# Two transformer blocks on one core: all heads of the first block inside the input projection and w_out, w_out in two column halves

### Which function is being tuned?

```python
mod = silu(c) @ w_ada + b_ada                       # 2048 x 12288: six parts of 2048
h = rmsnorm(x, g_pre_attn) * (1 + sc_a) + sh_a
qa, ka, va, qb, kb, vb = split(h @ w_in, 6)         # 2048 x 6144
oa = dilated_mixture_attention(rope(qa) * s, rope(ka), va)  # 8 heads "A" of 128
oa = rmsnorm(oa, g_out_a)                           # per head
ob = differential_attention(rope(qb) * s, rope(kb), vb, lam)  # 8 heads "B", two maps each
ob = rmsnorm(ob, g_subln_b) * 0.2                   # per head
x = x + gt_a * rmsnorm(concat(oa, ob) @ w_out, g_post_attn)
h = rmsnorm(x, g_pre_ffn) * (1 + sc_f) + sh_f       # then gate, up, down of 5632
```

### Which lines change?

All six units run inside the streams of w_in and w_out. Starts become 36, 47, 58, 69 (B) and 80, 91 (A0, A1), all on banks 4 to 7; A1 ends at step 5 of w_out (step 101). The slots of w_in come in another order, so that the first four A heads' q, k and v are there first. Rope works on 1024 columns at a time: B at 26, 27, 33, 34, A at 66, 67, 89, 90, with buffers of its own (`rope`, 8 KB). The count goes into the mask as a logarithm, so ACT's accumulator holds the denominator. For B units the weights aren't multiplied by reciprocals: map 1 is added to map 0 with one factor per row. The norm of a head is worked from its unscaled output: ACT squares it in PSUM (step 9), POOL makes one factor per head and row from squares and reciprocals (`head_factors`, five operations), and the output copy (step 10) multiplies by it. The gains are columns now and are applied when the transposed mix is split in hi and lo (`mix_hi`, `mix_lo`). The whole mix is kept split, so w_out can be cut in two column halves (16 tiles each, B heads first). The first half is squared at steps 17 and 18 and multiplied by the gate row at 19 and 20 of w_out. The ada products of parts 2 to 4 stand one a step from 15 to 122 save in 15 steps that are busy with rope or units, and two in the last three of these. The ada sums stand between the groups of a tile or between tiles. Two small loads and the dilated mask join POOL's early queue; its scratch is 8 KB.

The core of the diff (`ada_sums` in quarters, units' dictionaries, and names are left out; in order: constants, tiles, ada steps, starts, then POOL, TensorE twice, ACT, and VectorE three times):

```diff
-    dilated = np.where(count > 0, 0, NEG).astype(np.float32)
+    dilated = np.where(count > 0, np.log(np.maximum(count, 1)) * 128 ** 0.5, NEG).astype(np.float32)
...
-    WIN_C = [3072, 3584, 4096, 4608, 5120, 5632, 0, 512, 1024, 1536, 2048, 2560]
+    WIN_C = [3072, 3584, 4096, 4608, 5120, 5632, 0, 1024, 2048, 512, 1536, 2560]
...
-    N_WO = row_tiles(a["w_out"][0], KD)
+    MIX_ORDER = [*range(8, 16), *range(8)]
+    N_WO = len(weights)
+    for half in range(2):
+        for kt in MIX_ORDER:
+            weights.append((a["w_out"][0][kt * P:(kt + 1) * P, half * TILE:(half + 1) * TILE], 0))
...
-    for i, n in enumerate([*range(31, 48), *range(48, 60, 2), *range(60, 69)]):
-        ada_at[n].append(64 + i)
-    for i in range(26):
-        ada_at[73 + i * 3 // 2].append(96 + i)
-    ADA_BETWEEN = list(range(122, 128))
+    BUSY = (26, 27, 33, 34, 66, 67, 82, 85, 88, 89, 94, 98, 99, 104, 105)
+    free = [t for t in range(15, 123) if t not in BUSY]
+    for i in range(96):
+        ada_at[N_IN + free[min(i, len(free) - 1 - (95 - i) // 2)]].append(64 + i)
...
-    B_STARTS = (45, 58, 69, 80)
+    STARTS = {"B0": 36, "B1": 47, "B2": 58, "B3": 69, "A0": 80, "A1": 91}
+    V_SLOT = {"B0": 4, "B1": 4, "B2": 5, "B3": 5, "A0": 8, "A1": 11}
+    MIX_AT = {"B0": (81, 2), "B1": (84, 2), "A0": (93, 0), "A1": (104, 4)}
...
+        def head_factors(u):
+            f, r = sq2[:, root_slots(u)], rden[u["par"]][:, 0:8:2] if u["diff"] else rden[u["par"]][:, :]
+            G.wait_ge(*s_pr.at(u["name"], 1))
+            own(G.tensor_tensor(f, r, r, ALU.mult))
+            G.wait_ge(*s_sqs.at(u["name"]))
+            own(G.tensor_tensor(f, f, sq[:, root_slots(u)], ALU.mult))
+            own(G.tensor_scalar(f, f, 1.0 / P, EPS, ALU.mult, ALU.add))
+            own(G.tensor_tensor(f, f, mhalf[:, 0:4 if u["diff"] else 8], ALU.pow))
+            G.tensor_tensor(f, f, r, ALU.mult).then_inc(*s_rsq.next(u["name"]))
...
+        def block_unit(name, t):
+            if t == STARTS[name]:
+                if name == "B0":
+                    T.wait_ge(*s_rope.at("Bk", 1))
+                    T.wait_ge(*s_post.at("in", 3))
+                else:
+                    T.wait_ge(*(s_oa if BEFORE[name][0] == "B" else s_ov).at(BEFORE[name], 1))
+                if name[0] == "A":
+                    T.wait_ge(*s_rope.at(name, 1))
+            if t == STARTS[name] + 8:
+                T.wait_ge(*s_post.at("in", V_SLOT[name]))
+            unit_step(U[name], t - STARTS[name])
...
+        for v in range(28):
+            n, idx = N_WO + v, v % 16
...
+            if v == 0:
+                out_tile(n, (0,), True, False)
+                T.wait_ge(*s_post.at("in", 11))
+                out_tile(n, (1,), True, False).then_inc(*s_mm.next(n))
+            else:
+                out_tile(n, range(MT), idx == 0, idx == 15).then_inc(*s_mm.next(n))
+            block_unit("A1", 96 + v)
+            if 96 + v == MIX_AT["A1"][0]:
+                mix_transposes("A1")
+            if v == 9:
+                ada_sums(3, 6)
...
+            if v == 27:
+                T.wait_ge(*s_sqs.at("y_attn", 0, 0))
+                T.wait_ge(*s_half0.at(0))
+                ada_sums(4, 0)
...
+            elif step == 9 and u["normed"]:
+                n_out = 2 if u["diff"] else 4
+                for t in range(MT):
+                    A.wait_ge(*s_o.at(name, t))
+                    for i in range(n_out):
+                        k = root_slots(u).start + n_out * t + i
+                        ins = A.activation(sc1[:, (4 * t + i) * P:(4 * t + i + 1) * P], pair_of(u, t)[:, 0, i * P:(i + 1) * P], ACT.Square,
+                                           accum_out=sq[:, k:k + 1])
+                ins.then_inc(*s_sqs.next(name))
...
+                    if u["diff"]:
                         own(V.reciprocal(r, d))
+                        own(V.scalar_tensor_tensor(r[:, 1:4:2], r[:, 1:4:2], lam[:, 3:4], d[:, 0:4:2], ALU.mult, ALU.mult))
+                        for h in range(2):
+                            ins = V.scalar_tensor_tensor(sc[:, 2 * h, :], sc[:, 2 * h + 1, :], r[:, 2 * h + 1:2 * h + 2], sc[:, 2 * h, :], ALU.mult, ALU.add)
...
+        def mix_lo(key):
+            col = C_GSUB if key[0] == "B" else C_GOUT
+            for b in range(2):
+                hi, lo = mix_bank_parts(key, b)
+                V.wait_ge(*s_mixa.at(1, key, b))
+                V.scalar_tensor_tensor(lo, ps[:, MIX_AT[key][1] + b, :], cols[:, col:col + 1], r32(hi), ALU.mult, ALU.subtract).then_inc(*s_mixv.next(1, key, b))
...
+            if v in (19, 20):
+                m = v - 19
+                V.wait_ge(*s_gbe.at(2, 0))
+                V.wait_ge(*s_sqs.at("y_attn", m, 0))
+                V.tensor_tensor(post_tmp[m][:, 0:TILE].rearrange("p (b n) -> p b n", b=2), ps[:, 2 * m:2 * m + 2, :],
+                                gate_row[:, 0:TILE].rearrange("p (b n) -> p b n", b=2), ALU.mult).then_inc(*s_half0.next(m))
```

More of the change, by code:

```diff
@@ L673, in tensor_program @@
                 T.wait_ge(*s_hl.at(H_IN, j))
[L674 to L678 removed]
+                col_tile(n, j, KD, 2 * s, h_hi, h_lo, between)
             if n in (3, 5, 7, 9):
@@ L942, in norm @@
             for m in range(MT):
-                A.wait_ge(*s_xa.at(i - 1, m))
-                square(x[:, m, :], slot + m, norm_x[m][:, :], name, m)
+                if i == H_FFN:
+                    for c in range(2):
+                        A.wait_ge(*s_xa.at(0, m, c))
+                        square(x[:, m, c * TILE:(c + 1) * TILE], (0, 6)[c] + m, norm_x[m][:, c * TILE:(c + 1) * TILE], name, m, c)
+                else:
+                    A.wait_ge(*s_xa.at(i - 1, m))
+                    square(x[:, m, :], slot + m, norm_x[m][:, :], name, m)
             for m in range(MT):
@@ new lines, in scalar_program @@
+        for v in range(29):
+            ahead(min(N_WO + v + 3, N_WO + 31))
+            if v == 0:
+                A.wait_ge(*s_mm.at(N_WO - 1))
+                in_post(11)
+            unit_step(U["A1"], 96 + v - STARTS["A1"])
+            if 96 + v == MIX_AT["A1"][0] + 1:
+                mix_hi("A1")
+            if v == 13:
+                A.wait_ge(*s_gbt.at(2, 0))
+                A.activation(gate_row[:, :].rearrange("p (b n) -> p b n", b=4), ps[:, 4:8, :], ACT.Copy).then_inc(*s_gbe.next(2, 0))
+            if v in (17, 18):
+                half_square(v - 17, 0)
@@ L1104, in mix_copies @@
+        for m in range(MT):
+            A.wait_ge(*s_sqs.at("y_attn", m, 0))
+        half_square(0, 1)
+        ahead(N_WO + 33)
+        half_square(1, 1)
         def mix_copies(i):
@@ L1588, in vector_program @@
-        for step in range(3):
-            for m in range(MT):
-                head_norm(m, 512, 4, 8 + 4 * m, hsq_a[2 + m], gout[0], 1.0, step, "A", 1, m)
-        modulation(3, 3)
+            if t == 53:
+                modulation(2, 2)
+            for part, c0, start in (("Bq", 3072, 26), ("Bk", 4096, 33)):
+                if 0 <= t - start < MT:
+                    if t == start:
+                        V.wait_ge(*s_post.at("in", 1 if part == "Bq" else 3))
+                        V.wait_ge(*s_trig.at())
+                    rope_columns(c0, TILE, t - start, 32, R_B, part)
@@ new lines, in vector_program @@
+            for g, start in enumerate((66, 89)):
+                if 0 <= t - start < MT:
+                    V.wait_ge(*s_post.at("in", (7, 10)[g]))
+                    rope_group(g, t - start)
+            for name in STARTS:
+                unit_step(U[name], t - STARTS[name])
+            for key in MIX_AT:
+                if t == MIX_AT[key][0] + 1:
+                    mix_lo(key)
+        for v in range(32):
+            n = N_WO + v
+            if v < 30:
+                beat(n)
+            unit_step(U["A1"], 96 + v - STARTS["A1"])
+            if 96 + v == MIX_AT["A1"][0] + 1:
+                mix_lo("A1")
+            if v in (2, 3):
+                gate_diagonal(2, C_GPOSTA, v - 2)
+            if v == 10:
+                modulation(3, 6)
+            if v in (19, 20):
[4 more added lines that the diff above has]
+                                gate_row[:, 0:TILE].rearrange("p (b n) -> p b n", b=2), ALU.mult).then_inc(*s_half0.next(m))
+            if v == 28:
+                modulation(4, 0)
+                gain(4, C_GFFN)
```

399 lines of the change are left out of this document (188 added, 211 removed).

### Where does the old version spend its time?

How to read it: one execution, slowest core, us unless ns; L and a number is a source line. 1 busy time by engine, 2 the same in 40 slices (tenths; PEclk the granted TensorE clock), 3 DMA queues, 4 the chain that set the end, 5 groups by cost and what they waited for, 6 DMA issues and landing times.

```text
span 2594.7 us, 28114 instructions
## 1 busy us (share of the span) xinstructions
PE 2445.4 (94%) x11175; PEld 2031.3 (78%) x11175; DVE 1632.6 (63%) x1727; ACT 1176.0 (45%) x1469; POOL 45.5 (2%) x77
## 2 busy tenths in 40 slices
PE   5989997898999999999989999798899999999998
PEld 4878775686888888878868888786788888788886
DVE  7989687898886575645555666455544444455555
ACT  4444444344443444444444454544544444444443
POOL 2000000100000000000000000000000000000000
PEclk9899998898999999999999999999899999999999
DMA  9999676396876666556646655053366666555553
GB/s 342 387 369 314 219 253 214 145 350 207 301 260 198 187 189 192 180 178 195 193 148 181 182 167 189 15 189 128 104 195 183 186 186 185 179 194 194 195 195 114
DMA packets 220100, 530.48 MB, mean 204 GB/s; under 512 B 16555, under 2 KB 19505, under 8 KB 219329
## 3 DMA queue, kind: packets, MB, share of 16 engines
q1 hardware_dynamic: 218560, 526.71, 61.9%
q10 hardware_dynamic: 880, 1.48, 0.2%
q0 software_dynamic: 528, 0.49, 0.1%
HBM read 526.53 MB, written 2.10 MB: 204 GB/s over the span
## 4 chain that ended last, share of the span: by engine, by line
PE 85%; DVE 8%; DMA 3%; ACT 2%; issue 1%; POOL 1%; ACTq 0%; DVEq 0%; POOLq 0%
PE ps L515 26%; PE ps L516 26%; PE ps L517 26%; PE ps L511 2%; DMA raw<-in_w_in 1%; PE ps L629 1%; DVE silu_gate L1646 1%; DVE ada_acc L1289 1%; PE ps L574 1%; DVE neg_max L1417 1%; PE ps L606 1%; DVE wlo L1275 1%; DVE ada_acc L1302 1%; DVE w_s L1416 1%; PE ps L618 1%
## 5 line engine op out<-in xcount | busy, mean ns | idle before, releaser
L909 ACT ACTIVATE whi<-raw 128x1024 fp32r<-128x1024 f32 (+1 forms) x802 | 848.1, 1058 | 1240.8 <-PE ps L517 1174.5
L1275 DVE TENSOR_TENSOR wlo<-raw,whi 128x1024 fp32r<-128x1024 f32 (+1 forms) x802 | 974.7, 1220 | 550.6 <-ACT whi L909 549.5
L515 PE MATMUL ps<-whi,h_hi 128*128 128x512 f32 (+1 forms) x1952 | 772.0, 396 | 9.6 <-DVE h_lo L1350 5.7
L516 PE MATMUL ps<-whi,h_lo 128*128 128x512 f32 (+1 forms) x1952 | 764.1, 391 | 0.0
L517 PE MATMUL ps<-wlo,h_hi 128*128 128x512 f32 (+1 forms) x1952 | 763.9, 391 | 0.0
L515 PE MATMUL ps<-whi,src_hi 128*128 128x512 f32 x1152 | 452.4, 393 | 11.7 <-DVE src_lo L1368 7.5
L516 PE MATMUL ps<-whi,src_lo 128*128 128x512 f32 x1152 | 451.6, 392 | 0.0
L517 PE MATMUL ps<-wlo,src_hi 128*128 128x512 f32 x1152 | 451.2, 392 | 0.0
L515 PEld LDWEIGHTS ps<-whi,h_hi 128*128 128x128 f32 x1952 | 370.4, 190 | 89.6 <-DVE h_lo L1350 6.5
L517 PEld LDWEIGHTS ps<-wlo,h_hi 128*128 128x128 f32 x1952 | 369.9, 189 | 76.9
L516 PEld LDWEIGHTS ps<-whi,h_lo 128*128 128x128 f32 x1952 | 370.0, 190 | 74.4 <-issue 0.5
(11 more groups left out here) (248 smaller groups left out, 1366.0 us busy)
## 6 DMA issues: line engine op xcount, KB each, us to landing
raw<-in_w_up SPq DMA_DIRECT2D x216, 512.0 KB, 3.7
raw<-in_w_down SPq DMA_DIRECT2D x216, 512.0 KB, 3.9
raw<-in_w_ada SPq DMA_DIRECT2D x192, 512.0 KB, 6.0
raw<-in_w_in SPq DMA_DIRECT2D x168, 512.0 KB, 4.4
raw<-in_w_gate SPq DMA_DIRECT2D x88, 512.0 KB, 3.8
raw<-in_w_out SPq DMA_DIRECT2D x64, 512.0 KB, 4.3
raw<-in_w_k_cross SPq DMA_DIRECT2D x8, 512.0 KB, 10.1
raw<-in_w_v_cross SPq DMA_DIRECT2D x8, 512.0 KB, 8.7
```

The lines of the kernel that those rows point to most:

```text
L515: T.matmul(dst, ah, bh, start=first, stop=False)
L516: T.matmul(dst, al, bh, start=False, stop=False)
L909: A.activation(whi[n % SPLIT][:, 0:size], raw[f % RAW][:, 0:size], ACT.Copy).then_inc(*s_hi.next(n))
L1275: V.tensor_tensor(wlo[n % SPLIT][:, 0:size], raw[w_fetch[n] % RAW][:, 0:size], r32(whi[n % SPLIT][:, 0:size]), ALU.subtract).then_inc(*s_l ...
```

### How fast was the old version?

| | |
|---|---|
| median of 3 runs | 2590.68 us (2588.68 to 2594.86) |
| the profiled execution | 2596.06 us, its span 2594.7 us |
| TensorE matmul busy | 2445.4 us, 94% |
| TensorE weight load busy | 2031.3 us, 78% |
| VectorE busy | 1632.6 us, 63% |
| ScalarE busy | 1176.0 us, 45% |
| GpSimd busy | 45.5 us, 2% |
| mean granted TensorE clock | 0.966 |
| read from HBM | 526.53 MB, 204 GB/s |

### Faster or slower?

New time over old: 0.9835, so faster.

The changed kernel takes 2548.8 us (median of 4 runs, 2547.2 to 2551.3) against 2591.6 us of the kernel before beside it (4 runs, 2588.7 to 2594.9): ratio 0.9835, 95% interval 0.9823 to 0.9848. That is 42.8 us less by the medians and 45.8 us by the two profiled executions (2594.7 and 2548.9 us). The forecast was 34 us and 2556.7.

The account below looks back on a forecast made before the run. TensorE was taken as the limit wherever weights stream, except a 62.3 us gap and a 20.4 us norm. 30.9 - 3 + 3.4 + 1.8 + 1.5 - 0.8 = 33.8, kept as 34: 2590.7 - 34 = 2556.7 us, range 2547 to 2567 (0.62).

Parts of the forecast that it names:

- The 31.4 us of moved TensorE work: Matmuls and transposes of the 62.3 us gap, plus part 4's sums, return between weight tiles; net gain 30.9 us.
- Lost time: TensorE waits and half clock in the w_in and w_out streams: 27 us against 24 before, so -3.
- A1's start: At step 91 TensorE waits about 3.2 us for A0's outputs, with 2 us of half clock: 5.2.
- The tail: Behind w_out's last matmul, half squares let the transposes start about 3.4 us earlier: +3.4.
- The first part and the gate stage: Sums spread inside tiles of w_in's first part and the gate stage remove half clock: +1.8 and +1.5.
- The start's loss on POOL's queue: Two more small loads ahead of the positions delay VectorE's first products and the ring: -0.8, at best 0.
- (b): Rival: VectorE becomes the bound in steps 28 to 100, losing 46 us instead of 27; 2576 us, chance 0.16.
- (c): Rival: POOL's factor chain holds ACT and VectorE, 11 us per unit; slower than before, 2615 us, chance 0.04.
- Rival (a): Waits in the stream are covered better than summed, lost time 10 rather than 27; 2540 us, chance 0.15.
- Rival (d): Half of (c) on top of the forecast's waits, within 0.2% of the kernel before: 2588 us, chance 0.03.
- The rule on the port: POOL and VectorE block each other on a shared port; by it the sum would be some 5 us worse.
- The table loads: Squares between exponentials on ACT: unchanged forecast; the skill's rule read strictly costs six units 2 x 2.7 us each.

Follow-up runs that it names:

- experiment 4: Changed kernel with four more POOL operations, results unread, in each unit's factor chain: 2560.3 us, ratio 0.9883 to the kernel before.
- experiment 7: Changed kernel with both column halves squared and multiplied after w_out's last tile, part 4's sums in the idle time there: 2544.8 us, ratio 0.9824.
- experiment 6: Changed kernel with the multiplication of all weights back on VectorE, unread, in step 5 of the four B units: 2565.4 us, ratio 0.9894.
- experiment 3: Changed kernel with A1 and its mix transposes run alone between w_in and w_out, no weight tile beside them: 2563.4 us, ratio 0.9896.
- experiment 1: Changed kernel with the sums of ada parts 3 and 4 in quarters inside w_out's tiles 9 and 27, not behind them: 2551.4 us, ratio 0.9850.
- experiment 2: Changed kernel with the sums of part 2 in one piece behind tile 52 instead of inside it: 2549.3 us, ratio 0.9839.
- experiment 5: The changed kernel again without any edit, on another chip: 2548.8 us, ratio 0.9833 to the kernel before.
- experiment 10: As experiment 9, but part 2's sums and modulation stay at steps 52 and 53 as in the changed kernel: 2550.7 us, ratio 0.9852.
- experiment 8: Changed kernel with ada products moved from steps 29 and 31 to 98 and 99, part 2's sums and modulation to step 54: 2545.2 us, ratio 0.9821.
- experiment 9: Changed kernel with the edits of experiment 7 and experiment 8 together: 2542.3 us, ratio 0.9818 to the kernel before.

### Why was the prediction right, and where its sum was off?

The direction and the mechanism hold: the gap's waiting goes, its matmuls come back in the stream. By its own steps, over the stretch from tile 34 to the gate stage, I forecast 31.3 us and 38.1 were measured (428.8 against 390.7 us).

- *The 31.4 us of moved TensorE work* stand. A check: the eleven tiles of A0 (96 to 106) have no wait in them and took 10.3 us more than eleven times 2.72, where A0's work and two pieces of the mix are priced at 10.4. 110 tiles at 2.72 are 299.2, the tail is 17.3, the moved work with the B units' own and the sums of part 2 is 53.1; together 369.6 of 390.7. Lost time is the rest, 21.
- *Lost time* was the term that was mis-sized: I had 27, it is 21 (24 before). The forecast's 27 are about 18 of waiting and 9 of half clock; the runs have 9.0 of waiting and so about 12 of half clock. Too high were the waits: none at A1's start (5.2 forecast with its clock), none at A1's step 10 (1.5), none with the doubled products (1), 0.7 us for POOL, at B2's start (3). Too low was the clock. Taken as what their tiles took over 2.72 us and the priced work, B0 to B3 lost 5.5, 2.6, 2.7 and 4.3 us, 15 together where I had 12.5, though their waits at p were 7.1 and not 8. And behind the sums of parts 3 and 4 another 5.1 us of half clock lie, where 3 were allowed for the whole stretch. These errors go against each other, so part of the forecast's closeness is luck.
- *A1's start* was forecast at 3.2 us of waiting and had none. I priced the squares at 0.39 us where they take 0.27, and four of the eight ran before A0's last PV matmuls were done. They ended at 410.1 us, and the chain on POOL, 410.3 to 414.7, ran beside the rope piece on VectorE, which ended at 415.3. So POOL cost nothing here: its time lay beside work that VectorE had to do anyway. A0's outputs were written by 416.6, and TensorE wanted them at 417.0. The timelines of POOL and VectorE (start, length, engine, line, operation):

```profile
410.30 0.69 POOL L514 TENSOR_TENSOR root_mean_square<-root_mean_square,sum_of_squares 128x8 f32<-128x8 f32 x1 [12.39 <-ACT w_s L1082]
411.07 0.57 POOL L515 TENSOR_SCALAR root_mean_square<-root_mean_square 128x8 f32<-128x8 f32 x1
411.73 2.49 POOL L516 TENSOR_TENSOR root_mean_square<-root_mean_square,minus_half 128x8 f32<-128x8 f32 x1
414.29 0.42 POOL L517 TENSOR_TENSOR root_mean_square<-root_mean_square,reciprocal 128x8 f32<-128x8 f32 x1
```

```profile
414.57 0.69 DVE L1653 TENSOR_TENSOR proj<-rope_t,rope_u 128x512 f32<-128x512 f32 x1
415.30 1.29 DVE L1534 TENSOR_TENSOR proj<-ps,root_mean_square 128x512 f32<-128x512 f32 x2
```

  The margin was 0.4 us. Experiment 4 took it away, and the wait of 1.9 us at this place appeared.
- *The tail* was 3.4 by forecast and is 3.2; from the last w_out matmul to the first gate matmul it is 17.33 us, "near 17". But the sum set it in one line and the 3.5 us of part 4's sums that pay for it in another. Side by side they show a step that earns nothing, and experiment 7 confirmed it.
- *The first part and the gate stage*: +1.0 and +1.5 by forecast, 2.8 and 2.3 measured. The start's loss on POOL's queue came and went: VectorE's first operation on the positions started at 15.31 instead of 14.22 us and the first weight tile at 29.24 instead of 28.15, but the second tile started at the same time in both. The rest gained more, by clock (1.00 instead of 0.85 from 60 to 100 us).
- *What I said would show it.* "No stretch over 4 us without a weight matmul" was wrong by the block of part 3's sums, 4.67 us at a falling clock. "The largest waits at p of B0" was right, "and at A1's first transposes" wrong.
- *The rivals.* The wait in (b), VectorE, and that in (c), POOL, both exist: experiments 6 and 4 give 7.7 us of VectorE work a price of about 12 us in this stretch (16.6 by the times) and 18.6 us of POOL work a price of 11.5. The kernel stands close to both edges on the good side. Rival (a), everything covered, came true for A1 and not for B, and so the time lies between it and the forecast. (Rival (d), half of (c)'s extra loss on top of my waits, comes to 2586 by its own numbers and not to 2588.)
- *The rule on the port.* POOL's operations were lengthened: with VectorE idle in experiment 3 the four took 0.20, 0.20, 1.64 and 0.20 us, beside VectorE they took those above, and in B1, on half as many elements, these:

```profile
294.74 1.16 POOL L514 TENSOR_TENSOR root_mean_square<-root_mean_square,sum_of_squares 128x4 f32<-128x4 f32 x1 [8.25 <-ACT w_s L1082]
295.99 2.24 POOL L515 TENSOR_SCALAR root_mean_square<-root_mean_square 128x4 f32<-128x4 f32 x1
298.32 1.93 POOL L516 TENSOR_TENSOR root_mean_square<-root_mean_square,minus_half 128x4 f32<-128x4 f32 x1
```

  VectorE's weren't: 1.221 and 1.280 us against 1.222 and 1.280, and the 23 of them that ran beside a POOL operation have means of 1.221 and 1.279. The Trainium skill (SBUF — State Buffer, section "SBUF: two separate sides") has either engine blocked by the other; this trace shows it for POOL only, and the 5 us that the rule would have cost didn't come.
- *The table loads* stayed at one of L1067 in the whole span, 1283 ns, with 32 squares between exponentials. What the Trainium skill (ScalarE: Activation LUTs, section "Table sets: the hidden batching unit") warns of doesn't happen with this pair of functions.

That the clock halves behind a wait is shown by the windows above; why the same sums keep it in one kernel and lose it in another wasn't settled. Experiments 1 and 2 speak against the place of the sums as the cause, and experiment 5 against chance alone. This matters for steps of 2 to 4 us: such a step can't be read from one trace, since 3.2 us at tiles 121 and 122 and 1.6 us at tile 59 come and go with no change of the code there.

### What carries over to other kernels?

Small serial work (heads, norms) that stands alone between two weight streams costs its waiting; put between tiles it costs little more than its matmuls, as long as each chain on the side engines ends before the tile that needs it, so count that margin for each chain, since here it was 0.4 us. Price a wait of TensorE in the stream at about twice its length (1.6 to 2.3 times in experiments 4, 6 and 10), because the clock falls behind it. Before work is taken early to shorten a tail, ask what ran free in that tail and now has to be paid.

### What did the runs show of the hardware that I had not expected?

- A 4.0 us wait cost 9.2 us (experiment 10). By tile 121, 6.2 us more of waiting cost 12.4 us (experiment 6) and 7.5 us more cost 11.7 (experiment 4).
- Behind the same two waits, 2.3 us together, the next tile took 4.38 and 4.44 us in two executions of the changed kernel and 2.83 to 2.85 us in experiments 1, 2, 3 and 7.
- Behind 32 matmuls of one column the granted clock was 0.53 and 0.51 over 5 us in two executions of the changed kernel, 0.61 or 0.62 over 4.4 us in the traces of experiments 3, 4, 6 and 10, and 1.00 in those of experiments 2, 7, 8 and 9, with the same sums there.
- One and the same POOL operation on four elements (the factor's multiply and add) took 0.51 us in B2, 1.10 in B0 and 2.24 in B1, and VectorE's own durations didn't move.
- An ACT square with its accumulator on 128 columns takes 0.27 us where the exponential of that shape takes 0.39.
